# Stick-breaking suffix sums in two passes of fp32r on split summands

## What was changed

The summands of 128x768 get buffers of their own: `sp` and `sp_lo` where the values of an earlier branch lie, `sp_hi` in the scratch for squares. ACT rounds `sp` to fp32r (`sp_hi`), DVE subtracts that from `sp` (`sp_lo`), and TensorE runs each of the large sums twice, over `sp_hi` and over `sp_lo`, with fp32r copies of the two stationary tables that ACT makes once. The sums over the meta keys' own summands (`spm`) and the mask's matmuls stay as they were. The first matmul of a block now waits for the lower part too.

```diff
     def stick_sums(layer, p):
-        yield from pe.wait_ge(s.small_v, ("keep_a", layer, p))
+        yield from pe.wait_ge(s.act_hi, ("sp", layer, p))
+        yield from pe.wait_ge(s.act_lo_v, ("sp", layer, p))
         yield from pe.wait_ge(s.small_v, ("keep_b", layer, p))
...
         for half in range(2):
-            z, s0, s1 = ps[:, SB_ + half, :], sp[:, half, :SEQ], sp[:, half, SEQ:384]
-            add(z[:, :SEQ], m.const("suffix"), s0)
-            add(z[:, 128:SEQ], m.const("minus"), s1)
+            z = ps[:, SB_ + half, :]
+            for sp in (m.sp_hi, m.sp_lo):
+                s0, s1 = sp[:, half, :SEQ], sp[:, half, SEQ:384]
+                add(z[:, :SEQ], m.suffix_r[:, :], s0)
+                add(z[:, SEQ:384], m.suffix_r[:, :], s1)
+                add(z[:, 128:SEQ], m.minus_r[:, :], s1)
             add(z[:, :128], m.ident_b[:, :], m.strict_b[:, :])
-            add(z[:, SEQ:384], m.const("suffix"), s1)
             i = add(z[:, SEQ:384], m.ident_b[:, :], m.strict_b[:, :])
         i.then_inc(*s.suffixed((layer, p, 0)))
         for half in range(2):
-            z, s0, s1 = ps[:META, TB_ + half, :], sp[:, half, :SEQ], sp[:, half, SEQ:384]
-            add(z[:, META:TOK2], m.const("minus")[:, :META], s0)
-            add(z[:, META + 128:TOK2], m.const("minus")[:, :META], s1)
+            z = ps[:META, TB_ + half, :]
+            for sp in (m.sp_hi, m.sp_lo):
+                s0, s1 = sp[:, half, :SEQ], sp[:, half, SEQ:384]
+                add(z[:, META:TOK2], m.minus_r[:, :META], s0)
+                add(z[:, META + 128:TOK2], m.minus_r[:, :META], s1)
...
 ACT, at the end of stick_scores:
+        yield from act.wait_ge(s.small_v, ("keep_a", layer, p))
+        activation(m.sp_hi[:, :, :], m.sp[:, :, :], ACT.Copy).then_inc(*s.act_hi(("sp", layer, p)))
...
 DVE, at the end of stick_scores:
+    def summand_lo(layer, p):
+        yield from vec.wait_ge(s.act_hi, ("sp", layer, p))
+        i = tt(m.sp_lo[:, :, :], m.sp[:, :, :], m.sp_hi[:, :, :].bitcast(F32), ALU.subtract)
+        i.then_inc(*s.act_lo_v(("sp", layer, p)))
```

More of the change, by code:

```diff
@@ L266, in __init__ @@
         self.h = [place(f"h_{n}", KC, TOK2, dt=F32R) for n in ("hi", "lo")]
+        self.sq_at = self.at
         self.sq = place("sq", 2, 512)
@@ L274, in __init__ @@
         self.params = [place(f"params_{i}", n1 if i < DEPTH else n2) for i in range(LAYERS)]
+        self.p_raw_at = self.at
         self.p_raw = place("p_raw", 2, SEQ)
@@ L339, in __init__ @@
         self.ptm3 = self.kr[:META, :256]
-        self.sp, self.exm, self.spm = self.mv[:, 0:2, :], self.rot2[:META, :, :], self.rn2[:META, :, :]
+        self.exm, self.spm = self.rot2[:META, :, :], self.rn2[:META, :, :]
+        end = self.at
+        self.at = attention
+        self.sp, self.sp_lo = place("sp", 2, 384), place("sp_lo", 2, 384, dt=F32R)
+        assert self.at <= attention + 6144
+        self.at = self.sq_at
+        self.sp_hi = place("sp_hi", 2, 384, dt=F32R)
+        self.at = self.p_raw_at
+        self.suffix_r, self.minus_r = place("suffix_r", 128, dt=F32R), place("minus_r", 128, dt=F32R)
+        self.at = end
         self.at = stage
@@ L1365, in stick_sums @@
     def stick_sums(layer, p):
-        sp, spm, q0 = m.sp, m.spm, first_query(layer)
-        yield from pe.wait_ge(s.small_v, ("keep_a", layer, p))
+        spm, q0 = m.spm, first_query(layer)
+        yield from pe.wait_ge(s.act_hi, ("sp", layer, p))
+        yield from pe.wait_ge(s.act_lo_v, ("sp", layer, p))
         yield from pe.wait_ge(s.small_v, ("keep_b", layer, p))
@@ L1727, in second_gains @@
             yield from act.wait_ge(s.second_in, "consts")
+            activation(m.suffix_r[:, :], m.const("suffix"), ACT.Copy)
+            activation(m.minus_r[:, :], m.const("minus"), ACT.Copy)
             activation(m.strict_b[:, :], m.const("strict_neg"), ACT.Copy).then_inc(*s.copied_s("strict"))
@@ L2286, in stick_scores @@
     def stick_scores(layer, p):
-        sp, spm = m.sp[:, :, :384], m.spm
+        sp, spm = m.sp[:, :, :], m.spm
         yield from vec.wait_ge(s.logged, ("a", layer, p))
         stt(sp, ps[:, SB_:SB_ + 2, :384], 0.0, m.ex[:, :, :], ALU.max, ALU.add).then_inc(*vec.stepped())
-        diagonal = m.sp.rearrange("p s (a b c) -> p s a b c", a=2, b=2)[:, :, :, 0, :]
+        diagonal = m.sp[:, :, :].rearrange("p s (a c) -> p s a c", a=3)[:, :, ::2, :]
         strict = m.const("strict_01").unsqueeze(1).unsqueeze(1).to_broadcast([128, 2, 2, 128])
@@ L2297, in stick_scores @@
             i.then_inc(*s.small_v(("keep_b", layer, p)))
+            yield from summand_lo(layer, p)
             return
```

## The computation

```python
z = _scores(qb, k, scale)
mask = ((kidx[None, :] < qi[:, None]) & kvalid[None, :])[None, None]
log_keep = jnp.where(mask, jax.nn.log_sigmoid(-z), 0.0)
suffix = lax.cumsum(log_keep, axis=3, reverse=True) - log_keep
a = jnp.where(mask, jnp.exp(jax.nn.log_sigmoid(z) + suffix), 0.0)
return jnp.einsum('bhqk,bhkd->bhqd', a.astype(v.dtype), v)
```

## Baseline

| | before |
|---|---|
| median of 3 | 1947.37 us (1944.93 to 1949.41) |
| profiled execution | 1945.92 us, span 1944.6 us |
| TensorE busy | 1881.8 us (97%) |
| weight loads (PEld) busy | 1776.9 us (91%) |
| DVE busy | 1208.5 us (62%) |
| ACT busy | 1028.7 us (53%) |
| granted TensorE clock, mean | 0.998 |

### Its profile

The page is one execution under the profiler, slowest core; times in us unless marked ns, Lnnn a source line. Parts: engine busy times, 40 slices in busy tenths (PEclk is TensorE's granted clock), DMA queues, the critical chain, the costliest instruction groups (busy, mean ns, idle before and its releaser), DMA issues.

```text
span 1944.6 us, 35914 instructions
## 1 busy us (share of the span) xinstructions
PE 1881.8 (97%) x15282; PEld 1776.9 (91%) x15282; DVE 1208.5 (62%) x1929; ACT 1028.7 (53%) x1832; POOL 53.0 (3%) x53
## 2 busy tenths in 40 slices
PE   5999999999999999999999999999999999899999
PEld 5879999999879999999999789999999987799999
DVE  4566776557566776556676467765456664667643
ACT  4454665445454665446645656554446456556542
POOL 0010000000010000000000000000000000000000
PEclk9999999999999999999999999999999999999999
DMA  7513455455513455453432223454444321344543
GB/s 263 220 67 131 174 200 178 192 205 189 219 66 131 175 213 183 188 207 141 150 109 91 84 109 130 162 186 172 175 172 141 122 96 67 122 152 174 188 181 131
DMA packets 46079, 304.02 MB, mean 156 GB/s; under 512 B 6368, under 2 KB 9184, under 8 KB 9696
## 3 DMA queue, kind: packets, MB, share of 16 engines
q1 hardware_dynamic: 41792, 290.59, 40.9%
q10 hardware_dynamic: 4128, 11.14, 1.5%
HBM read 300.10 MB, written 1.05 MB: 155 GB/s over the span
## 4 chain that ended last, share of the span: by engine, by line
PE 77%; DVE 10%; ACT 6%; issue 4%; DMA 1%; ACTq 1%; DVEq 0%
PE ps L965 66%; DVE units_lo L1889 4%; PE ps L1372 2%; ACT units_hi L1488 2%; ACT e L1633 1%; PE ps L1341 1%; DMA raw_units<-in_stream 1%; PE ps L1241 1%; PE ps L1247 1%; DVE small L2087 1%; PE ps L1288 1%; PE ps L1313 1%; DVE sums L1900 1%; ACT gate L1856 1%; ACT e L1784 0%
## 5 line engine op out<-in xcount | busy, mean ns | idle before, releaser
L1889 DVE TENSOR_TENSOR units_lo<-raw_units,units_hi 128x1024 fp32r<-128x1024 f32 (+2 forms) x548 | 661.5, 1220 | 116.9 <-ACT units_hi L1488 115.7
L1488 ACT ACTIVATE units_hi<-raw_units 128x1024 fp32r<-128x1024 f32 (+2 forms) x548 | 557.8, 1039 | 168.4 <-PE ps L965 152.7
L965 PE MATMUL ps<-h_hi,units_hi 128*128 128x256 f32 (+1 forms) x2512 | 395.5, 290 | 25.8 <-ACT units_hi L1488 20.7
L965 PE MATMUL ps<-h_hi,units_lo 128*128 128x256 f32 (+1 forms) x2512 | 377.5, 283 | 4.7 <-DVE units_lo L1889 4.7
L965 PE MATMUL ps<-h_lo,units_hi 128*128 128x256 f32 (+1 forms) x2512 | 375.7, 283 | 1.1 <-POOL h_lo L2374 1.1
L965 PEld LDWEIGHTS ps<-h_hi,units_hi 128*128 128x128 f32 x2512 | 334.7, 188 | 43.6 <-ACT units_hi L1488 21.6
L965 PEld LDWEIGHTS ps<-h_hi,units_lo 128*128 128x128 f32 x2512 | 332.5, 188 | 7.9 <-DVE units_lo L1889 7.4
L965 PEld LDWEIGHTS ps<-h_lo,units_hi 128*128 128x128 f32 x2512 | 332.1, 188 | 1.7 <-POOL h_lo L2374 1.5
L965 PE MATMUL ps<-ff_hi,units_hi 128*128 128x256 f32 (+1 forms) x1024 | 141.0, 280 | 0.0
L965 PE MATMUL ps<-ff_lo,units_hi 128*128 128x256 f32 (+1 forms) x1024 | 140.9, 280 | 0.0
L965 PE MATMUL ps<-ff_hi,units_lo 128*128 128x256 f32 (+1 forms) x1024 | 140.9, 280 | 0.0
(11 more groups left out here) (381 smaller groups left out, 2263.6 us busy)
## 6 DMA issues: line engine op xcount, KB each, us to landing
raw_units<-in_stream SPq DMA_DIRECT2D x274, 1024.0 KB, 4.8
w_k<-in_w ACTq DMA_DIRECT2D x4, 1024.0 KB, 7.2
w_v<-in_w ACTq DMA_DIRECT2D x4, 1024.0 KB, 16.0
consts<-in_consts SPq DMA_DIRECT2D x1, 1136.0 KB, 14.1
x_res<-in_x SPq DMA_DIRECT2D x1, 1024.0 KB, 6.1
out_x<-x_res SPq DMA_DIRECT2D x8, 128.0 KB, 5.2
consts<-in_consts ACTq DMA_DIRECT2D x1, 928.0 KB, 7.9
merge<-merge ACTq DMA_DIRECT2D x8, 68.2 KB, 2.1
```

The lines of the kernel that those rows point to most:

```text
L965: i = matmul(out, stationary, moving, start=start and at == 0, stop=stop and at == len(passes) - 1, skip_group_check=True)
L1488: i = activation(m.hi[:, slot, cols], m.raw[:, u % NRAW, cols], ACT.Copy)
L1889: i = tt(m.lo[:, slot, cols], m.raw[:, u % NRAW, cols], m.hi[:, slot, cols].bitcast(F32), ALU.subtract)
```

## Measured

The edit hardly moved the run time (+0.34%).

The changed kernel took 1952.61 us (median of 9, 1948.07 to 1955.64) against 1946.99 us for the kernel before (median of 9, 1942.08 to 1949.41). The ratio is 1.0034, 95% interval 1.0026 to 1.0042: slower by 5.6 us.

A forecast was written before the change was run, and what follows sets the result against it. The prediction took TensorE to bound the kernel, idling at sums whose summands are late. From 1947.4 us, 1.5 us saved in the sums and 6.5 us of added waiting gave about 1952.5 us, range 1943.5 to 1960.

The forecast's parts named there:

- What bounds the kernel: Stick-breaking blocks: TensorE bounds the kernel and has nothing else to run once it reaches a sum whose summands are late.
- The saving of the sums: Suffix sums in eight stick-breaking blocks: two fp32r passes save about 0.2 us a block, 1.5 us for the kernel.
- two bounds: Twelve 128-column fp32r matmuls a block: 0.7 us at the fp32r rate, 2.6 us at the fp32 rate; 1.9 us taken.
- The bound named for the other side: 128-column matmuls at full fp32r rate: 11 us saved against 6.5 us of waits, 1943 us; chance of faster 0.17.
- The delay of the sums: Ahead of the sums: second block pays 1.0 us, third and fourth about 0.8, first up to 0.9; 6 to 7 us.

## Review

### Why the total was right and its make-up wrong

The changed kernel took 1952.6 us, 5.6 us more than before; the prediction had said about 1952.5 us, from 1.5 us saved in the sums and 6.5 us more of waiting. The main cause of the slowdown is TensorE's clock. The split of the summands makes the sums start later, the idle gaps of TensorE ahead of them grow from 2.6, 2.5 and 1.0 us to 3.4, 3.5 and 2.0 us, the granted clock falls to half behind each of them (0.50, 1.2 GHz), and it stays there for 17, 10 and 10 us. With dummy fp32 matmuls laid into these gaps, and nothing else changed, the clock stayed at 1.00 over the stick-breaking blocks and the kernel took 1941.72 us instead of 1952.61 us: the lost clock is worth 10.9 us, and without it the change is a gain on the 1947.65 us of the kernel before.

**What bounds the kernel: right.** The prediction held that TensorE sets the pace, and that it idles when it reaches sums whose summands are late. The later start without the cheaper sums cost 9.5 us (1957.19 against 1947.65 us), which is waiting and clock together.

**The saving of the sums: the term that was mis-sized most.** The prediction priced the twelve 128-column fp32r matmuls of a block at 0.16 us each, between two bounds, and got 0.2 us a block and 1.5 us in all. In the trace after the change they follow one another at 0.11 us (1113.99 to 1114.10), those of 256 columns hardly slower, and the eight whose weights have only 16 columns at about 0.09 us, and the whole set of sums takes 3.49 us at full clock instead of 4.68 us: 1.2 us a block, 9.5 us over eight. The runs agree: with the clock kept up by fillers, fp32r sums against fp32 sums are worth 8.9 us (1941.72 against 1950.58 us), and the cheaper sums without the later start (both passes over one rounded tile, the lower part left out, the matmuls as many and as large) took 8.4 us off the kernel before. The bound named for the other side, a saving of 11 us and a time of 1943 us, was close to what this term really was. Interpolating between two bounds was the weak step: in the trace before, weight loads overlapped matmuls in every product, and nothing there showed an fp32r matmul paying the fp32 rate.

**The delay of the sums: right in all, less so in its split.** The prediction took about 1.0 us more in the second blocks, 0.8 us in the next ones, 6 to 7 us in all. TensorE idled 0.82 us longer in the third layer's second block and 1.06 and 0.97 us longer in the two gaps of the fourth layer. The other blocks, by the kernel with the later start and fp32 sums, waited some 0.4 to 0.7 us each where they had not waited before, rather than 0.8 or 0.9 us. From the first scores of a layer's stick-breaking blocks to the mask matmul behind them, summed over the two layers, the kernel with the later start, fp32 sums and fillers took 141.6 us; the kernel before took 136.7 us, of which about 1.7 us are its own lost clock (an estimate: half of 3.4 us at half clock; its sums there took 6.32 us instead of 4.67 us). That leaves 6.6 us of delay.

**The clock: missing.** The sum carried no term for it, although the trace before held the sign. In the fourth layer a gap of 2.46 us was followed by 3.4 us at half clock, while one of 2.59 us in the third layer was followed by none: the kernel before already lost clock at such a gap at times, and the change made the gaps up to a microsecond longer. Over the blocks of the profiled executions the 10.2 us (136.7 to 146.9 us) divide into 10.1 us saved by the sums (141.6 against 131.5 us, both with fillers), 6.6 us of delay, and 15.4 us of lost clock after the change (146.9 against 131.5 us) less 1.7 us before it. These are differences of the same four times, so that they add up is no check of them. The profiled execution of the changed kernel was its slowest; by the medians of all runs the clock's share is 10.9 us.

So the predicted 1952.5 us met the measured 1952.6 us by luck: some 8 us of saving and some 11 us of lost clock, of which the kernel before lost some 2 us already, were both missing from the sum and nearly cancelled. The mechanism that the prediction told, idle time against a small saving, is not why the kernel is slower: the saving exceeds the idle time.

**Why the clock cost more than the later start explains.** The later start with fp32 sums lost only 3.4 us at half clock behind each gap and gained 6.6 us from fillers in the gaps; the changed kernel lost 17, 10 and 10 us behind gaps of the same length and gained 10.9 us. Added matmuls behind the gaps showed that the work right behind them makes the difference: 33 fp32 matmuls there left the kernel at 1952.10 us with the clock at 0.996 in most runs, and 66 fp32r matmuls in their place gave 1965.76 us and 0.985 to 0.988. The cheaper sums thus made the lost clock last longer. It is not the number format as such: behind another gap of the kernel before, fp32r products of 272 columns ran while the clock came back within 3.4 us. Why these fp32r matmuls of 128 and 256 columns delay its return although TensorE is recorded as busy stays open: no run varied their columns or the share of weight loads alone, and the fp32r fillers were twice as many as the fp32 ones and, at half clock, over sooner (4.06 against 5.89 us).

### What to carry to other kernels

Before a change lengthens a wait of the engine that sets the pace, look at the clock row around the waits that are there already: a gap that is followed by a half-clock stretch in one place, and not in another of the same length, says that longer gaps may cost several times the added idle time. Here some 2.8 us more in three gaps cost 10.9 us of clock with the fp32r sums, and 6.6 us with the fp32 sums. When a wait of a few microseconds can't be removed, matmuls into a free bank can keep the clock up, here worth 10.9 us for 33 fp32 matmuls laid into the gaps; fp32r ones behind the gaps did harm (1965.76 us), and fp32r ones inside them were not tried. And when a prediction meets the time, still check its terms, since two wrong ones can cancel.

### What the runs showed that was not expected

- Fp32r matmuls with 128x128 weights followed one another at 0.11 us for 128 columns, hardly less than the about 0.125 us of 272 columns: with under half the columns little was saved.
- The length of a half-clock stretch differed with what ran right behind the gap. Behind the gaps ahead of the sums, with fp32 work, it was 3.4 us five times (kernel before once, later start alone three times, fp32 fillers once), 7 us once and none once (both with fp32 fillers), with fp32r work it was 10 or 17 us in the seven cases in which the clock fell (changed kernel three, fp32r fillers three, cheaper sums alone once), with TensorE busy from the end of the gap on. Elsewhere in the traces fp32r products filled half-clock stretches of 3.4 us (kernel before) and 6.8 us (changed kernel, behind a gap of 2.44 us).
- A gap of 2.0 us was enough for a fall with fp32r sums, fp32 sums or fp32r fillers behind it, while with fp32 fillers behind it the clock did not fall. Behind the blocks of the kernel before it fell after idle times of 1.30 and 0.71 us close together.
